# The convolution layer of an eight-core Trainium2 backbone: other counts of prompt groups between the depthwise taps and inside the second pointwise layer

### What is the reference?

```python
def conformer_conv(h, pw1_w, pw1_b, dw_w, dw_b, cn_g, cn_b, pw2_w, pw2_b):
    a, gte = jnp.split(h @ pw1_w + pw1_b, 2, axis=-1)
    u = a * jax.nn.sigmoid(gte)
    u = lax.conv_general_dilated(u, dw_w[:, None, :].astype(u.dtype), ..., feature_group_count=D_MODEL) + dw_b   # width 31
    u = jax.nn.silu(layer_norm(u, cn_g, cn_b))
    return u @ pw2_w + pw2_b

def sq_relu_mlp(h, w1, b1, w2, b2):
    return jnp.square(jax.nn.relu(h @ w1 + b1)) @ w2 + b2
...
        # layer i = 1
        op = conformer_conv(hp, *cw)
        os_ = conformer_conv(hs, *cw)
        yp = post_norm_update(yp, op, g1p, ln1_g[i], ln1_b[i])   # layer_norm(alpha*x + gate*sub)
        ys = post_norm_update(ys, os_, g1s, ln1_g[i], ln1_b[i])
        yp = post_norm_update(yp, sq_relu_mlp(modulate(yp, sh2p, sc2p), *mw), g2p, ln2_g[i], ln2_b[i])
        ys = post_norm_update(ys, sq_relu_mlp(modulate(ys, sh2s, sc2s), *mw), g2s, ln2_g[i], ln2_b[i])
```

### Which lines change?

Between the samples' tap steps stand two groups of the prompt's MLP in place of one. Four groups in place of eight run ahead of the taps, and nine in place of sixteen behind each half of them. The samples' second pointwise layer is cut after its first tile: six of the prompt's groups run between its two tiles, and the norm of the second tile begins one step after its last group, not seven. No matmul, eviction, load or norm is added or left out; 74 groups instead of 72 are used up inside `conv_part`, and 16 instead of 24 stand behind the second pointwise layer.

```diff
-    part, plan, rest = conv_part(1, b1[1] + b1[2] + b1[3], 8, 1, 16, len(main))
+    part, plan, rest = conv_part(1, b1[1] + b1[2] + b1[3], 4, 2, 9, len(main))
     main += part
-    main += linear(1, "pw2")
-    plans += [plan] + [norm((1, "pw2", t), after(main, ("lin", 1, "pw2", 0, t, 7)) + 1 + 6 * t, 1, 1) for t in range(2)]
-    main += rest
+
+    second = linear(1, "pw2")
+    main += second[:8] + rest[:6] + second[8:]
+    plans += [plan] + [norm((1, "pw2", t), after(main, ("lin", 1, "pw2", 0, t, 7)) + 1 + 0 * t, 1, 1) for t in range(2)]
+    main += rest[6:]
```

### Where does the old version spend its time?

How to read it: one execution, slowest core, us unless ns; L and a number is a source line. 1 busy time by engine, 2 the same in 40 slices (tenths; PEclk the granted TensorE clock), 3 DMA queues, 4 the chain that set the end, 5 groups by cost and what they waited for, 6 DMA issues and landing times.

```text
span 1615.9 us, 32378 instructions; the slowest of 8 cores (1604.8 to 1615.9 us)
## 1 busy us (share of the span) xinstructions
PE 1480.5 (92%) x12068; PEld 740.3 (46%) x12068; DVE 734.3 (45%) x1298; ACT 781.2 (48%) x1281; POOL 344.8 (21%) x431
## 2 busy tenths in 40 slices
PE   1899888999999999999989999999998999999996
PEld 0444432343345446555655455465444444444444
DVE  0245765656655865311333457521142448522217
ACT  0657366645543646134170667524244456852347
POOL 1044821100002543001211045400021116200011
PEclk9999998999999999999999999999999999999998
DMA  9978750178444459454225242435134434554402
GB/s 173 271 173 136 112 81 1 27 130 138 73 113 101 83 91 161 86 88 71 49 36 104 53 79 53 79 55 99 33 63 72 88 69 79 129 106 79 79 1 105
DMA packets 29784, 146.10 MB, mean 90 GB/s; under 512 B 3136, under 2 KB 5696, under 8 KB 15936
## 3 DMA queue, kind: packets, MB, share of 16 engines
q0 software_dynamic: 22896, 121.06, 43.9%
q1 hardware_dynamic: 6736, 22.97, 4.2%
HBM read 250.38 MB, written 10.49 MB: 161 GB/s over the span
## 4 chain that ended last, share of the span: by engine, by line
PE 73%; ACT 8%; issue 7%; DMA 5%; DVE 4%; POOL 2%; ACTq 0%; DVEq 0%; POOLq 0%; SPq 0%
PE ps L687 32%; PE ps L697 22%; PE ps L721 7%; PE ps L743 4%; DMA RING<-W 3%; ACT ps L817 2%; PE ps L711 2%; PE ps L637 2%; PE ps L670 2%; POOL ARENA L1157 1%; PE ps L709 1%; ACT ARENA L793 1%; ACT HS L762 1%; PE ps L618 1%; DMA ARENA<-xT 1%
## 5 line engine op out<-in xcount | busy, mean ns | idle before, releaser
L687 PE MATMUL ps<-ARENA,RING 128*128 128x512 bf16 (+2 forms) x2368 | 475.4, 354 | 4.1 <-DVE ARENA L1041 2.0
L687 PEld LDWEIGHTS ps<-ARENA,RING 128*128 128x128 bf16 x2368 | 226.5, 98 | 224.3 <-issue 24.1
L697 PE MATMUL ps<-HP,RING 128*128 128x512 bf16 x1024 | 237.7, 382 | 7.1 <-issue 2.6
L697 PE MATMUL ps<-HS,RING 128*128 128x352 bf16 (+1 forms) x1280 | 237.1, 342 | 7.3 <-ACT ARENA L819 7.2
L1041 DVE SCALAR_TENSOR_TENSOR ARENA<-ps,COEF,ARENA 128x352 f32<-128x352 f32 (+2 forms) x208 | 130.4, 632 | 213.3 <-PE ps L687 212.9
L817 ACT ACTIVATE ps<-ps,VEC 128x512 f32<-128x512 f32 (+1 forms) x224 | 134.5, 600 | 186.7 <-PE ps L697 184.2
L1126 POOL DMA_DIRECT2D RING<-W x97 | 53.8, 556 | 727.1 <-PE ps L687 290.0
L1041 DVE SCALAR_TENSOR_TENSOR RP<-ps,COEF,RP 128x512 f32<-128x512 f32 x160 | 119.7, 749 | 142.6 <-PE ps L687 142.0
L697 PEld LDWEIGHTS ps<-HS,RING 128*128 128x128 bf16 x1280 | 124.0, 98 | 114.3 <-issue 14.6
L793 ACT ACTIVATE ARENA<-ps 128x1024 bf16<-128x1024 f32 (+1 forms) x132 | 119.7, 907 | 89.3 <-PE ps L637 86.9
L827 ACT ACTIVATE ARENA<-ARENA 128x512 bf16<-128x512 f32 (+2 forms) x120 | 62.6, 541 | 189.4 <-PE ps L711 143.5
(11 more groups left out here) (115 smaller groups left out, 1665.7 us busy)
## 6 DMA issues: line engine op xcount, KB each, us to landing
RING<-W POOLq DMA_DIRECT2D x97, 1024.0 KB, 10.1
RING<-W POOLq DMA_DIRECT2D x56, 256.0 KB, 6.3
ARENA<-xT SPq DMA_DIRECT2D x3, 1408.0 KB, 15.5
ARENA<-xS SPq DMA_DIRECT2D x1, 4224.0 KB, 19.5
yP<-RP SPq DMA_DIRECT2D x8, 512.0 KB, 8.9
RP<-xP SPq DMA_DIRECT2D x1, 2048.0 KB, 18.0
RP<-xP POOLq DMA_DIRECT2D x1, 2048.0 KB, 47.1
ARENA<-xH SPq DMA_DIRECT2D x1, 2048.0 KB, 25.0
```

The source lines that it names most:

```text
L687: i = pe.matmul(ps[:, b, 0:tw], slot[:, kc, m % 4 * 128:(m % 4 + 1) * 128], src[:, kc, c0:c0 + tw], start=kc == 0, stop=kc == 7)
L697: i = pe.matmul(ps[:, b, 0:tw], slot[:, kc, m % 4 * 128:(m % 4 + 1) * 128], H[s][:, kc, a0:a0 + tw], start=kc == 0, stop=kc == 7)
```

### How fast was the old version?

| | before |
|---|---|
| time, median of 3 (lowest to highest) | 1622.54 us (1617.74 to 1702.6) |
| the profiled execution: its own time / its span | 1617.42 us / 1615.9 us |
| TensorE matmul busy | 1480.5 us, 92% of the span |
| ScalarE / VectorE / GpSimd busy | 781.2 / 734.3 / 344.8 us |
| chain that ended last: TensorE / ScalarE / issue / DMA / VectorE | 73% / 8% / 7% / 5% / 4% |
| spans of the eight cores | 1604.8 to 1615.9 us |
| mean granted TensorE clock of the cores | 0.984 to 0.988 of full speed |

### Faster or slower?

New time over old: 0.9971, so close to no change.

| | before | after |
|---|---|---|
| time, median of 18 (lowest) | 1621.11 us (1617.18 us) | 1617.85 us (1611.33 us) |
| ratio after / before, 95% interval | | 0.9971, [0.9959, 0.9982] |
| span of the profiled execution | 1615.9 us | 1614.0 us |
| end of the samples' GLU (the gated first pointwise layer) to the samples' last MLP, median of the 8 cores | 253.4 us | 247.2 us |
| of it, pauses over 0.4 us without a releaser among the taps, summed, median of the cores (lowest to highest) | 7.2 us (4.1 to 8.1) | 1.3 us (0.5 to 2.4) |

The kernel became faster by 0.29%, 4.7 us of 1621. The two stretches of the table make -6.2 and +1.6 us, together -4.6 us.

The account below looks back on a forecast made before the run. TensorE was taken to bound the kernel, with only short waits and lowered clock to win. Gains of 6 us and most of 1.8 us, less 3 us, made about 5 us off 1622.5: 1617.5 us, range 1609 to 1627.

Parts of the forecast that it names:

- Pauses and clock: Among the samples' taps: instructions arriving late pause TensorE and lower its clock (about 4.5 us); half of both won, 6 us.
- the taps of the prompt's convolution: Prompt's own taps, with two narrower groups between them, still pause three times, 7.0 us, so the samples' pauses need not vanish.
- ScalarE's eviction: Where eight prompt groups met the norm's last scaling: most of the 1.8 us that ScalarE's evictions cost is won.
- The crowded norms: Behind the second pointwise layer, with only 16 prompt groups left, norms crowd VectorE, GpSimd and ScalarE: 3 us added.
- The slower kernel that the prediction feared: Norms of the second pointwise tile and prompt's last MLP overlap, samples' last MLP waits, pauses stay: about 1628 us.

### Why was the prediction right?

**The main cause.** The kernel gained because TensorE no longer stands still among the samples' taps waiting for its own instructions. In the kernel before, weight loads and short tap matmuls met: every core paused two to five times, 7.2 us in the median, and its clock then ran at half speed (1.2 GHz) for some us, which cost 3.4 us more. With two groups between taps 1.3 us and 0.0 us are left. The late instructions can be seen: all 25 of these pauses end 1.2 to 1.6 us after a packet of instructions has landed. At the pause that all cores share the next packet started 3.5 to 5.4 us after the first of the 128 matmuls in hand, and after the change, at a like place, 3.6 to 4.5 us; but with two groups between taps these 128 matmuls last 5.64 us, not 3.97.

The proof that it is the loads: the kernel before with an eighth of the weight bytes there had no such pause, its clock stayed at 1.00, and it took 0.992 of the time. By what the loads hold the packets back stays open. The proof that it is not the way in which loads are issued: with the changed kernel's way of loading the old order gained nothing (0.9994), and with the old way of loading the new order kept its gain (0.9944).

**Pauses and clock: right in kind, too small.** The prediction read the pauses in the middle of a step as instructions arriving late, and counted half of 7.9 us of pauses and some 4.5 us of clock as won, 6 us. In the medians of the cores 5.9 us of pauses and 3.4 us of clock were won, 9.3 us. The step that failed was to take the taps of the prompt's convolution, earlier in the same kernel, as the measure: they pause for 7.0 us with two groups between them. The 7.0 us are the slowest core's; the median of the cores is 5.6 us. And their groups are 352 columns wide: tap and groups there start every 3.99 us, for 112 matmuls, so 128 matmuls are used up in 4.6 us. The samples' taps used them up in 4.1 us (104 in 3.33 us) before and in 5.8 us (112 in 5.06 us) after. At 4.1 us pauses made 7.2 us, at 4.6 us 5.6 us, at 5.8 us 1.3 us; with the same groups in column halves, 128 matmuls in 5.1 us, 2.0 us. That is the order to be expected if the rate decides, and the packets' start times say the same. It is not a clean series: other loads fall among the prompt's taps, and no run varied the rate alone far enough.

A pause can cost more than its own length. In the kernel before, on core 4 (busy PE, PEld, DVE, ACT, POOL; PEclk, DMA share, GB/s):
```profile
1235.00:1240.00 5.00, 4.12 (x64) 1.46 (x65) 0.12 (x1) 0.00 (x0) 0.00 (x0) 0.66 0.73 138
1240.00:1245.00 5.00, 4.68 (x201) 2.92 (x172) 1.38 (x2) 0.00 (x0) 0.00 (x0) 1.00 0.01 3
```
Behind a pause of 3.3 us, which ended at 1235.7 us, the granted clock costs 1.7 us (34% of 5 us) although TensorE is busy again. Behind the changed kernel's pauses among the taps it stayed at 1.00, except behind the longest, of 1.9 us.

**ScalarE's eviction: right.** The 1.8 us in which TensorE waited for ScalarE, where eight groups met the convolution norm's swish, were counted as won, and they are gone on every core.

**The crowded norms: right in kind, too small.** The prediction added 3 us for norms behind the pointwise layer. By difference it was 6.5 us: 11.1 us were won among the taps, with ScalarE's eviction, and 4.6 us of them are left when the samples' last MLP ends. The largest new wait is at a place that the prediction did not name, the six groups between the pointwise layer's tiles. ScalarE's timeline of the changed kernel there:
```profile
1303.64 0.65 ACT L819 ACTIVATE ps<-ps,VEC 128x512 f32<-128x512 f32 x1
1304.38 0.60 ACT L821 ACTIVATE ARENA<-ps 128x512 bf16<-128x512 f32 x1
1304.87 0.80 ACT L855 ACTIVATE HS<-ARENA,VEC 128x512 bf16<-128x512 f32 x1
1305.58 0.62 ACT L829 ACTIVATE ARENA<-ARENA 128x512 bf16<-128x512 f32 x1
1306.09 0.65 ACT L819 ACTIVATE ps<-ps,VEC 128x512 f32<-128x512 f32 x1
```
For each group ScalarE does two evictions, one swish of the convolution's norm and one square of the pointwise norm, 2.45 us (1303.64 to 1306.09), while TensorE needs about 1.7 us for a group and less than 0.6 us for sums. ScalarE falls behind, and the second tile waits for the swish, 2.3 us in all on every core, 2.1 us of it for the last one. On every core the clock then falls, here or behind the waits in the last MLP (on core 2 at both places), each time for about 1.7 us:
```profile
1375.00:1380.00 5.00, 3.00 (x12) 1.18 (x11) 5.00 (x8) 4.82 (x10) 3.27 (x3) 0.90 0.00 0
1380.00:1385.00 5.00, 5.00 (x19) 2.05 (x18) 5.00 (x7) 4.26 (x8) 4.16 (x3) 0.76 0.01 3
```
(core 0 of the changed kernel, 10% and 24% of 5 us each). Waits in the last MLP stood there before too, 7.0 us a core, with the clock at 1.00 on seven of the eight cores; now they are 7.2 to 8.4 us. Together that is some 5 us; the last 1 to 1.5 us of the price are not located. The slower kernel that the prediction feared, with norms crowded while the pauses stay, came half true: the norms crowd, but the pauses went.

**The sum.** Gains of 9.3 and 1.8 us, less the price of 6.5 us, are the 4.6 us by which the traces became shorter from the samples' GLU to their last matmul; the times measured 4.7 us. The forecast of 5 us (1617.5 us) was met (1617.85 us) because the gains and the price both came out some 3.5 us larger than counted. The mechanism was right; that the number fits so closely is luck. With the pointwise layer left whole the changed kernel took 0.9969 of the time, against 0.9971 with the cut, so the cut does not explain the gain.

### To carry to other kernels

Where a busy engine stops in the middle of a step, without a releaser, at the same instruction on every core, look at what the DMA queues are doing, and whether an instruction packet lands just before the engine resumes: a stretch of many short matmuls that runs while big loads land can run out of instructions. Placing longer matmuls between the short ones is one remedy that keeps loads and work as they are; fewer bytes in that stretch did more here (from the samples' GLU to their last MLP 11.8 us less, against 6.2 us), but that run left the bytes out, and moving them elsewhere was not tried. Before moving work into a gap, add up for every helper engine what one group brings with all that is scheduled beside it, and count what the clock takes behind a wait, not the wait alone.

### What did the hardware show that was not expected?

- The pauses keep to the instruction stream, not to time: behind the same matmul on all eight cores, 128 matmuls with their weight loads apart. Each ends 1.2 to 1.6 us after an instruction packet has landed, while the share of the instruction queues in the DMA engines' time over the whole kernel is only 0.5%.
- Issuing the three loads in four parts did not shorten the pauses, neither in the old order (7.2 us a core with and without) nor in the new one (1.3 us in parts, 0.4 us whole).
